# A decoder step with a new plan of stages: picks by halves of heads, keys transposed ahead, Gelu over four units and gathers three units ahead

## The chip, the core and the metric

The kernel runs on one core of one Trainium2 chip. The metric is the device time of one execution in microseconds (us). The core has five engines with queues of their own: PE (TensorE, matrix products), DVE (VectorE), ACT (ScalarE), POOL (GpSimd) and SP (SyncE, which issues plain transfers). Sixteen DMA engines move data; the gathers of this kernel are issued by POOL.

## The reference, cut to what matters

One step of a one-layer decoder for 512 prompt tokens and 8 x 4 sample tokens: a gated delta layer and a sparse attention, an output projection, and then a retrieval over 16384 experts, where the larger part of the time goes:

```python
def peer(xn, w_q, sub_keys, u, v):
    q = (xt @ w_q).reshape(t, PEER_HEADS, 2, PEER_QDIM // 2)
    s = jnp.einsum('thcd,hcnd->thcn', q, sub_keys).astype(jnp.float32)
    s1, i1 = lax.top_k(s[:, :, 0], PEER_TOPK)
    s2, i2 = lax.top_k(s[:, :, 1], PEER_TOPK)
    cand = (s1[..., :, None] + s2[..., None, :]).reshape(...)
    top, pos = lax.top_k(cand, PEER_TOPK)
    eid = jnp.take_along_axis(cand_id, pos, axis=-1)
    gate = jax.nn.softmax(top, axis=-1)
    ...
        act = jax.nn.gelu(jnp.einsum('td,thkd->thk', xb, u[eb]), approximate=False)
        return jnp.einsum('thk,thkd->td', gb * act, v[eb])
```

There are 8 heads and 16 picks of each, so 128 experts for every token; the rows of u and v have 1024 float32 values. Attention of the sample tokens reads 1024 cached positions (8 pages of 128) and a window of 512 for each of the 8 sequences.

## The kernel before, in words

The first part (masks, input projection, convolution, delta layer, keys of the prompt) runs stage by stage and is not touched. The second part begins with `attend 0`. It has two strands of work.

**Stages.** Token tiles 0 to 3 are 128 prompt tokens each, tile 4 holds the 32 sample tokens. For each tile there is an attention stage (`attend_prompt_stage`, for tile 4 `attend_sample_stage`) and a route stage (`route_stage`: output projection from `mixT`, norm, query projection, scores against the keys, then top-k on DVE by `best`, and the picks and gates). Weights for the two projections come by SP through a ring of four slots, 16 chunks of 512 KB a tile. Each stage is one block: all engines meet at its end.

**Units.** The expert work is cut into 544 units, run through by the class `Experts`: units 0 to 511 hold pick k of all 128 tokens of a tile, the last 32 those of the sample tokens, four picks at once. For a unit POOL issues a gather of 128 rows of 8 KB (`uv`, u and v side by side, 1 MB) into one of nine slots (L1784); DVE multiplies by the tokens' `xn` and sums (the dot, L1799); ACT takes the Gelu (L1844); DVE multiplies by the gates (L1809). Then the weighted v is added, in one of two ways that `on_dve` chooses: DVE adds into `hres` (L1818), or ACT makes a diagonal matrix (L1856) and PE adds up in PSUM (L1874). Of the prompt's units every third is added on DVE, of the samples' none.

Each engine's program calls `ex.dve(dve, n)`, `ex.pe(pe, n)` and so on at places within a stage's own work: do units until n is reached. `PLAN` gives for each stage the unit that it ends at; `at(share)` places the calls between. So the order is written out by hand, and what one engine does between two calls holds up units there. Step n of DVE is: the dot of unit n; the gates' product where a batch of `BATCH` units is full; the add of unit n - `A_LAG`. POOL issues the gather of unit j once unit j - 9 has been added, up to `AHEAD` units beyond the stage's end. With `BATCH` 2, `A_LAG` is 3 and `AHEAD` 5.

In route 0 and attend 0 there are no units (`PLAN` ends both at 0), since the picks of tile 0 come at the end of route 0. In the sample stage the eight sequences go in four pairs: POOL gathers the pages of both sequences, SP loads their windows, and for each sequence `fill` turns the keys on PE (12 transposes by way of PSUM, copied by ACT and DVE to `kT` and `kwT`) and forms the compressed keys and values; then come scores, selection, softmax and values.

Of the kernel before, what the change touches and what calls it, by code (L numbers as in the profile page):

```python
# [1420 lines left out]
def attend_sample_stage(nc, I, O, S, ex, n0, n1):  # L1421

    NEW = NSAMP
# [3 lines left out]
    A_USES, D_USES = 2 * NQB + 3, 2 * NQB + 2  # L1427
    LO, HI = 1, 15
    at = lambda bb, i: n0 + int((n1 - n0) * (bb + i) / GROUPS_OF)
    with ExitStack() as ctx:  # L1430
# [54 lines left out]
        def _(pe):  # L1485
            def fill(bb, b):
                i = NQB * bb + b
                ua, ud = A_USES * bb + 2 * b, D_USES * bb + 2 * b
                pe.wait_ge(page_in[b], 16 * PAGES * (bb + 1))
                pe.wait_ge(win_in[b], 16 * (bb + 1))  # L1490
                if ua:
                    pe.wait_ge(a_ok, ua)
                for n in range(4):
                    mm = pe.transpose(p_t[0][:, n, :], pages[:, b, n, 2 * P:3 * P], S.ident[:, :])
                mm.then_inc(a_mm, 1)
                if ud:
# [17 lines left out]
            def scores(bb, b):  # L1514
# [3 lines left out]
                pe.wait_ge(a_ok, A_USES * bb + 2 * b + 2)  # L1518
                pe.wait_ge(d_ok, D_USES * bb + 2 * b + 2)
# [6 lines left out]
            for bb in range(GROUPS_OF):  # L1526
# [30 lines left out]
                ex.pe(pe, at(bb, 0.65))  # L1557
                pe.wait_ge(a_ok, ua + 2)
                pe.wait_ge(d_ok, ud + 2)
                for b in range(NQB):  # L1560
# [5 lines left out]
                    for n in range(4):  # L1566
                        pe.matmul(p_o[rows, 2, :], ptw[:, n, rows], win[:, b, n, P:2 * P],
# [4 lines left out]
                ex.pe(pe, at(bb, 0.78))  # L1572
# [5 lines left out]
        def _(dve):  # L1578
# [7 lines left out]
            for bb in range(GROUPS_OF):  # L1586
                for b in range(NQB):
                    i, ud = NQB * bb + b, D_USES * bb + 2 * b
# [3 lines left out]
                    dve.tensor_copy(kT[:, 512:].rearrange("p (n c) -> p n c", c=P), p_t[1][:, :, :]).then_inc(d_ok, 1)  # L1592
                    dve.wait_ge(d_mm, ud + 2)
# [4 lines left out]
                    ex.dve(dve, at(bb, 0.25 + 0.2 * b))  # L1598
# [17 lines left out]
                ex.dve(dve, at(bb, 0.55))  # L1616
# [15 lines left out]
                ud = D_USES * bb + 2 * NQB  # L1632
# [673 lines left out]
```

## Time and profile before

| | before |
|---|---|
| median of 3 runs | 2538.97 us (2528.88 to 2549.01) |
| the profiled execution | 2555.93 us, its span 2553.9 us |
| PE busy | 1729.3 us (68%) |
| DVE busy | 1500.3 us (59%) |
| ACT busy | 491.7 us (19%) |
| POOL busy | 884.7 us (35%) |
| moved by DMA | 671.05 MB, 587.24 MB of it gathers |
| first expert gather | 722.4 us |
| first and last dot | 737.4 and 2542.5 us |

The profile is one execution, with times in us from the start of the span. Busy time is that in which an engine has an instruction at work; DMA share is the mean busy share of the 16 DMA engines in a stretch, GB/s what they moved; PEclk is the granted clock of TensorE as a share of its full speed. A wait is shown as idle time with what ended it behind an arrow (`<-`). `ex_` names tiles of the expert units, `a_` of the prompt's attention, `as_` of the samples' attention, `r_` of the route.

### The profile page before, as it was taken

Reading aid. Unit: us, or ns where it says so; the run is one execution under the profiler, and the core shown is the slowest. Engines: PE = TensorE matmul, PEld = TensorE weight load, DVE = VectorE, ACT = ScalarE, POOL = GpSimd, SP = SyncE. Lnnn points to the kernel's source line nnn. Section 1 sums busy time; section 2 is a strip of 40 time slices with the busy share of each in tenths; the row PEclk is TensorE's granted clock in tenths of the full one; section 3 lists DMA queues with packets and bytes.
Section 4 is the critical chain, followed back from the end, with each engine's and each line's share of the span. In section 5 each row is a group of like instructions: output and inputs, shape, how many; then the busy total and the mean of one; then the engine's idle time right before and its main releaser. Section 6 shows DMA issues by size and latency. Waiting matters only on the chain. (4 is left out here: it accounts for less than half of the span.)

```text
span 2553.9 us, 19586 instructions
## 1 busy us (share of the span) xinstructions
PE 1729.3 (68%) x5580; PEld 896.8 (35%) x5580; DVE 1500.3 (59%) x3542; ACT 491.7 (19%) x1236; POOL 884.7 (35%) x740
## 2 busy tenths in 40 slices
PE   6998478837347855876667767554776576766567
PEld 3566478724123322332223332222333333322121
DVE  3101644262667398673987775792746473757954
ACT  1000421021123112421123321110212121211111
POOL 0000334120024133441434442235455655533442
PEclk9999589656669877889769998866778887888679
DMA  5000100053269897998969998976898888798697
GB/s 205 22 33 3 37 1 1 5 175 107 84 250 381 333 359 268 369 409 338 361 247 417 408 420 336 376 250 254 335 392 326 353 342 340 311 365 350 219 400 329
DMA packets 116768, 671.05 MB, mean 263 GB/s; under 512 B 13951, under 2 KB 23455, under 8 KB 46966
## 3 DMA queue, kind: packets, MB, share of 16 engines
q0 software_dynamic: 83456, 587.24, 58.2%
q1 hardware_dynamic: 33206, 82.56, 9.2%
q8 instruction: 46, 0.75, 0.1%
q14 instruction: 60, 0.49, 0.0%
HBM read 662.69 MB, written 10.80 MB: 264 GB/s over the span
## 5 line engine op out<-in xcount | busy, mean ns | idle before, releaser
L1874 PE MATMUL ex_out<-ex_uv,ex_diag 128*128 128x512 f32 (+1 forms) x1488 | 860.1, 721 | 397.2 <-ACT ex_diag L1856 366.2
L1784 POOL DMA_INDIRECT ex_uv<-in_peer_uv_dram,ex_pick x544 | 711.3, 1308 | 1145.3 <-PE ex_out L1874 642.4
L1799 DVE CUSTOM_DVE_ANT_0 ex_uv<-ex_uv,ex_xn 128x1024 f32<-128x1024 f32 x544 | 658.8, 1220 | 276.7 <-DMA ex_uv<-in_peer_uv_dram,ex_pick 251.9
L1874 PEld LDWEIGHTS ex_out<-ex_uv,ex_diag 128*128 128x128 f32 (+1 forms) x1488 | 301.8, 219 | 891.0 <-ACT ex_diag L1856 571.7
L1818 DVE SCALAR_TENSOR_TENSOR ex_hres<-ex_uv,ex_w,ex_hres 128x1024 f32<-128x1024 f32 x172 | 219.8, 1278 | 0.0
L1856 ACT ACTIVATE ex_diag<-sc_ident,ex_w 128x128 f32<-128x128 f32 x340 | 133.8, 394 | 385.8 <-DVE ex_w L1809 385.6
L1844 ACT ACTIVATE ex_ge<-ex_dots 128x2 f32<-128x2 f32 x272 | 55.3, 203 | 701.6 <-DVE ex_dots L1799 701.4
L247 PE MATMUL pj_acc<-sw_w_tok,mx_mixT 128*128 128x512 f32 (+3 forms) x320 | 125.3, 552 | 0.8 <-DVE mx_mixT L196 0.8
L1974 PE MATMUL r_acc<-ex_ring,mx_mixT 128*128 128x512 f32 (+1 forms) x160 | 81.5, 669 | 36.9 <-DMA ex_ring<-in_w_o_dram 28.7
L1974 PE MATMUL r_pq<-ex_ring,r_xnT 128*128 128x512 f32 (+1 forms) x160 | 81.1, 657 | 27.6 <-DMA ex_ring<-in_peer_wq_dram 21.7
L482 POOL TENSOR_TENSOR cv_sqs<-sg_cs 128x544 f32<-128x544 f32 x8 | 13.2, 1653 | 246.5 <-ACT sg_cs L464 246.5
L247 PEld LDWEIGHTS pj_acc<-sw_w_tok,mx_mixT 128*128 128x128 f32 (+1 forms) x320 | 55.8, 176 | 67.1 <-issue 60.8
L1212 POOL DMA_INDIRECT sa_region<-in_cache_nsa_kv_dram,sa_page_row x64 | 67.0, 1048 | 20.3 <-issue 19.2
L1974 PEld LDWEIGHTS r_acc<-ex_ring,mx_mixT 128*128 128x128 f32 (+1 forms) x160 | 30.7, 198 | 87.2 <-issue 53.4
L258 PE MATMUL pj_accs<-mx_mixT,pj_w_conv 128*128 128x272 f32 x192 | 59.8, 393 | 0.0
L260 PE MATMUL pj_acc<-mx_mixT,pj_w_conv 128*128 128x272 f32 x192 | 59.7, 392 | 0.0
L206 DVE COPY sh_h_tok<-pj_acc 128x512 f32<-128x512 f32 (+3 forms) x10 | 5.7, 572 | 88.5 <-PE pj_acc L247 88.5
L1974 PEld LDWEIGHTS r_pq<-ex_ring,r_xnT 128*128 128x128 f32 (+1 forms) x160 | 29.2, 192 | 78.7 <-issue 35.7
L1293 PE MATMUL a_p_t<-sa_kcT,sa_region 128*128 128x8 f32 (+3 forms) x32 | 6.6, 350 | 72.5 <-PEq L95 72.5
L2024 DVE TENSOR_TENSOR ex_hres<-r_acc,ex_hres 128x512 f32<-128x512 f32 (+1 forms) x10 | 6.4, 684 | 78.8 <-PEq L1981 78.8
L1270 PE MATMUL a_p_s<-sa_region 64*128 64x128 f32 (+3 forms) x128 | 51.7, 536 | 0.0
L1844 ACT ACT_TABLE_LOAD x40 | 51.3, 1283 | 0.7
(452 smaller groups left out, 2128.8 us busy)
## 6 DMA issues: line engine op xcount, KB each, us to landing
ex_ring<-in_w_o_dram SPq DMA_DIRECT2D x40, 512.0 KB, 6.4
ex_ring<-in_peer_wq_dram SPq DMA_DIRECT2D x40, 512.0 KB, 4.8
ex_uv<-in_peer_uv_dram,ex_pick POOLq DMA_INDIRECT x544, 9.9
sw_w_tok<-in_w_in_dram SPq DMA_DIRECT2D x8, 912.0 KB, 12.8
pj_w_conv<-in_w_in_dram SPq DMA_DIRECT2D x3, 2048.0 KB, 7.7
as_win<-in_state_win_kv_dram SPq DMA_DIRECT2D x8, 512.0 KB, 16.2
out_dram<-in_state_win_kv_dram SPq DMA_DIRECT2D x1, 4064.0 KB
sw_x<-in_x_prompt_dram SPq DMA_DIRECT2D x4, 512.0 KB, 4.0
```

Source lines behind the costliest of these rows:

```text
L247: mm = pe.matmul(acc[j % 4][0:ROWS[m], 0:n], xnT[:, k, m * P:m * P + ROWS[m]], w_tok[:, k, c:c + n], start=(k == 0), stop=(k == KD - 1))
L258: pe.matmul(accs[j % 2][:, 0:HALF], w, xnT[:, k, HALF:TOK], start=(k == 0), stop=(k == KD - 1))
L260: mm = pe.matmul(acc[j % 4][:, 0:HALF], w, xnT[:, k, 0:HALF], start=(k == 0), stop=(k == KD - 1))
L1212: pool.indirect_dma_start(pages[:, b, n, :], None, cache, bass.IndirectOffsetOnAxis(S.page_row[:, c:c + 1], 0)).then_inc(page_in[b], 16)
L1270: pe.matmul(p_s[br][:, 0:nk], S.qT[rows, j, m * P:(m + 1) * P], S.kT[rows, br, 0:nk], start=True, stop=True).then_inc(s_mm, 1)
L1784: pool.indirect_dma_start(self.uv[:, j % SLOTS, :], None, self.I["peer_uv"], bass.IndirectOffsetOnAxis(self.pick[:, m % 2, k:k + 1], 0))\
L1799: dve.tensor_tensor_reduce(u, u, self.xn[:, m % 2, :], 1.0, 0.0, ALU.mult, ALU.add, self.dots[:, n // BATCH % 2, at:at + 1])\
L1818: dve.scalar_tensor_tensor(out=self.hres[:, m % 2, :], in0=self.uv[:, s, D_MODEL:], scalar=self.w[:, j // BATCH % 4, j % BATCH:j % BATCH + 1],
L1844: act.activation(self.ge[:, b % 2, :], self.dots[:, b % 2, :], ACT.Gelu).then_inc(self.ge_ok, 1)
L1856: act.activation(self.diag[:, i % D_SLOTS, 0:r], shape, ACT.Copy, scale=self.w[:, j // BATCH % 4, j % BATCH:j % BATCH + 1]).then_inc(self. ...
L1874: mm = pe.matmul(self.out[0:r, half, :], self.diag[:, i % D_SLOTS, 0:r], self.uv[:, s, c:c + 512], start=(j == ours[0]), stop=(j == ours[-1]))
L1974: mm = pe.matmul(out[part][0:r, :], lhsT(k), ex.ring[:, c % W_SLOTS, part * 512:part * 512 + 512], start=(k == 0), stop=(k == KD - 1))
```

## The change

- **Plan.** Units per stage: route 0 has 24 (none before), attend 1 30 (34), route 1 60 (46), attend 2 46 (51), route 2 60 (46), attend 3 60 (85), route 3 60 (46), the sample stage 130 (147), the last route 30 (45); 44 are left for the end in both.
- **Shares.** Which units DVE adds goes by the stage: every second in attends and in the sample stage, two of three in the first 30% of a route and none in the rest, every third at the end; none of tile 4.
- **Halves of heads.** A prompt tile's top-k, picks and gates are made for four heads and then for the other four, and `ready` is raised for each half. In the last route the scores are spread by DMA from 32 to 128 partitions first, so that each partition has two heads and DVE works on 4 sources in place of 16.
- **Transposed keys.** The host lays the cached keys and the window's keys out transposed (page by page), so `fill` has no transposes and copies of keys, and scores read `pages` and `win` directly. The windows come in rows of 4 KB. Page gathers of the next pair are issued in fours between units.
- **Gelu by four.** `BATCH` is 4, so one Gelu and one product with the gates serve four units; `A_LAG` becomes 5 and `AHEAD` 3, with nine slots as before.

```diff
-    for n in range(PAGES):
+    for n in some:
         c = (SEQS * bb + b) * PAGES + n
-        pool.indirect_dma_start(pages[:, b, n, :], None, cache,
+        pool.indirect_dma_start(pages[:, b, n, :], None, I["cache_rows"],
...
-                    gather_pages(pool, I, S, pages, page_in, bb, b)
-                    ex.pool(pool, at(bb, 0.1 + 0.1 * b))
-                ex.pool(pool, at(bb, 0.78))
+                    for g in range(2):
+                        gather_pages(pool, I, S, pages, page_in, bb, b, range(4 * g, 4 * g + 4))
+                        ex.pool(pool, at(bb - 1, 0.72 + 0.14 * b + 0.07 * g))
+                ex.pool(pool, at(bb, 0.65))
...
-                for n in range(4):
-                    mm = pe.transpose(p_t[0][:, n, :], win[:, b, n, 0:P], S.ident[:, :])
-                mm.then_inc(a_mm, 1)
...
-                    pe.matmul(p_s[h][rows, :], q, kT[:, 512 * h:512 * h + 512], start=True, stop=True)
-                pe.matmul(p_w[rows, :], q, kwT[:, :], start=True, stop=True)
+                    pe.matmul(p_s[h][rows, :], q, pages[:, b, 4 * h:4 * h + 4, KS:KS + P], start=True, stop=True)
+                pe.matmul(p_w[rows, :], q, win[:, b, 0:WIN], start=True, stop=True)
...
-BATCH = 2
+BATCH = 4
...
     def on_dve(self, j):
 
-        m, k = self.tile(j)
-        return m < TILES - 1 and k % D_OF < D_TAKES
+        return SHARE[j]
...
-PLAN = [("attend", 0, 0), ("route", 0, 0), ("attend", 1, 34), ("route", 1, 80), ("attend", 2, 131), ("route", 2, 177),
-        ("attend", 3, 262), ("route", 3, 308), ("sample", 4, 455), ("route", 4, 500)]
+PLAN = [("attend", 0, 0), ("route", 0, 24), ("attend", 1, 54), ("route", 1, 114), ("attend", 2, 160), ("route", 2, 220),
+        ("attend", 3, 280), ("route", 3, 340), ("sample", 4, 470), ("route", 4, 500)]
+def shares():
+    out, n0 = [], 0
+    for stage, m, n1 in PLAN + [("end", TILES, UNITS + Y_LAG)]:
+        for n in range(n0, n1):
+            takes, of = {"attend": (1, 2), "sample": (1, 2), "end": (1, 3)}.get(
+                stage, (2, 3) if n < n0 + 0.3 * (n1 - n0) else (0, 1))
+            j = n - C_LAG
+            if 0 <= j < UNITS:
+                out.append(j < SEQ and j % of < takes)
+        n0 = n1
+    return out
...
-    at = lambda share: n0 + int(share * (n1 - n0))
+    if m == 0:
+        at = lambda share: n0 + int(max(share - 0.65, 0) / 0.35 * (n1 - n0))
+    else:
+        at = lambda share: n0 + int(share * (n1 - n0))
+    heads = 2 if sample else 4
...
+            if sample:
+                dve.wait_ge(sc_in, 16 * QUADRANTS)
+                picks(0, 0.3, 1)
+            else:
+                dve.wait_ge(sc_ok, 2)
+                picks(0, 0.3, 0.65)
+                dve.wait_ge(sc_ok, 4)
+                picks(1, 0.65, 1)
```

The order of instructions shows three places. First POOL around route 0: the rows from the block of that route to the block of attend 1 (`ex_uv` are the units' slots). Before:

```order
L2121 UNCONDITIONAL_BRANCH
L1784 DMA ex_uv<-in_peer_uv_dram,ex_pick 128x2048 x5
L1912 UNCONDITIONAL_BRANCH
L94 ISA
L1255 UNCONDITIONAL_BRANCH
L1784 DMA ex_uv<-in_peer_uv_dram,ex_pick 128x2048 x34
```

After:

```order
L2127 UNCONDITIONAL_BRANCH
L1754 DMA ex_uv<-in_peer_uv_dram,ex_pick 128x2048 x27
L1903 UNCONDITIONAL_BRANCH
L94 ISA
L1253 UNCONDITIONAL_BRANCH
L1754 DMA ex_uv<-in_peer_uv_dram,ex_pick 128x2048 x30
```

In route 0 stood the five gathers that run ahead; now 27 stand there, 24 units and three ahead.

Second, DVE in the top-k of route 3 (L1799 and L1769 are the dots, L1818 the adds, the `ex_w` rows the product with the gates). Before:

```order
L2057 MATCH_REPLACE r_big<-r_val,r_big 128x128 x16
L1799 ISA ex_uv,ex_dots<-ex_uv,ex_xn 128x1024
L1799 ISA ex_dots 128x1
L1799 ISA ex_uv,ex_dots<-ex_uv,ex_xn 128x1024
L1799 ISA ex_dots 128x1
L1809 TENSOR_TENSOR ex_w<-ex_ge,ex_gate 128x2
L1818 SCALAR_TENSOR_TENSOR ex_hres<-ex_uv,ex_w,ex_hres 128x1024
L2048 MAX r_val<-r_big 128x8 x16
```

After:

```order
L2050 MATCH_REPLACE r_big<-r_val,r_big 128x128 x8
L2040 MAX r_val<-r_big 128x8 x8
L2045 MAX_INDEX r_where<-r_val,r_big 128x8 x8
L1769 ISA ex_uv,ex_dots<-ex_uv,ex_xn 128x1024
L1769 ISA ex_dots 128x1
L1769 ISA ex_uv,ex_dots<-ex_uv,ex_xn 128x1024
L1769 ISA ex_dots 128x1
L1779 TENSOR_TENSOR ex_w<-ex_ge,ex_gate 128x4
L1769 ISA ex_uv,ex_dots<-ex_uv,ex_xn 128x1024
L1769 ISA ex_dots 128x1
```

A step over 16 sources (`x16`) with units between it and the next has become one over 8, three of them follow each other without units between, no add stands there any more, and the product with the gates takes four units.

Third, POOL in the sample stage (`sa_region` holds the cache pages, eight gathers a sequence). Before:

```order
L1212 DMA sa_region<-in_cache_nsa_kv_dram,sa_page_row 128x512 x8
L1784 DMA ex_uv<-in_peer_uv_dram,ex_pick 128x2048 x3
L1212 DMA sa_region<-in_cache_nsa_kv_dram,sa_page_row 128x512 x8
L1784 DMA ex_uv<-in_peer_uv_dram,ex_pick 128x2048 x25
L1212 DMA sa_region<-in_cache_nsa_kv_dram,sa_page_row 128x512 x8
L1784 DMA ex_uv<-in_peer_uv_dram,ex_pick 128x2048 x12
```

After:

```order
L1210 DMA sa_region<-in_cache_rows_dram,sa_page_row 128x512 x16
L1754 DMA ex_uv<-in_peer_uv_dram,ex_pick 128x2048 x21
L1210 DMA sa_region<-in_cache_rows_dram,sa_page_row 128x512 x4
L1754 DMA ex_uv<-in_peer_uv_dram,ex_pick 128x2048 x2
L1210 DMA sa_region<-in_cache_rows_dram,sa_page_row 128x512 x4
L1754 DMA ex_uv<-in_peer_uv_dram,ex_pick 128x2048 x2
```

Both sequences of the first pair now come ahead of any unit's gather, and the pages of the next pair come in fours, with two gathers of units between.

## Rows read from the trace of the kernel before

**Rows 1.** Windows by stage: start:end, length, each engine's busy time, PEclk, DMA share, GB/s.
```profile
737.40:826.30 88.90, 63.12 (x208) 32.40 (x206) 67.11 (x147) 39.57 (x89) 35.42 (x30) 0.88 0.95 378
826.30:1011.20 184.90, 122.59 (x253) 49.36 (x254) 134.59 (x363) 30.23 (x77) 54.67 (x47) 0.78 0.85 322
1011.20:1145.80 134.60, 104.76 (x312) 49.70 (x310) 97.91 (x197) 47.75 (x109) 61.99 (x50) 0.89 0.97 383
1145.80:1332.50 186.70, 118.63 (x249) 47.98 (x250) 136.96 (x364) 30.36 (x77) 59.85 (x47) 0.80 0.85 325
1332.50:1552.50 220.00, 159.70 (x452) 71.95 (x450) 158.46 (x292) 61.15 (x150) 99.55 (x84) 0.91 0.97 399
1552.50:1724.60 172.10, 109.89 (x232) 43.05 (x232) 131.72 (x348) 25.90 (x69) 56.69 (x46) 0.81 0.84 316
1724.60:2250.70 526.10, 350.30 (x1136) 176.16 (x1136) 290.95 (x580) 92.86 (x243) 291.47 (x212) 0.80 0.85 335
2250.70:2429.90 179.20, 110.44 (x232) 36.99 (x233) 128.51 (x345) 24.93 (x68) 64.08 (x45) 0.78 0.79 303
2429.90:2553.90 124.00, 87.59 (x168) 21.91 (x168) 64.34 (x118) 16.19 (x63) 45.97 (x39) 0.88 0.89 364
```

**Rows 2.** The same view, the third route in two parts.
```profile
1552.50:1629.00 76.50, 57.56 (x160) 24.80 (x160) 37.08 (x75) 13.54 (x33) 22.49 (x19) 0.96 0.90 339
1629.00:1724.60 95.60, 52.32 (x72) 18.26 (x72) 94.64 (x273) 12.37 (x36) 34.20 (x28) 0.70 0.79 299
```

**Rows 3.** One line (gathers): duration min/median/max, first and last start; then landing.
```profile
L1784 POOL DMA_INDIRECT ex_uv<-in_peer_uv_dram,ex_pick x544: 932/938/8436, 722.4 to 2528.9; - x182
...
DMA to landing us min/median/max: 5.3/9.9/17.2
```

**Rows 4.** Groups of instructions: count, busy us, mean ns, idle before, releaser.
```profile
L1799 DVE CUSTOM_DVE_ANT_0 ex_uv<-ex_uv,ex_xn 128x1024 f32<-128x1024 f32 x544 | 658.8, 1220 | 276.7 <-DMA ex_uv<-in_peer_uv_dram,ex_pick 251.9 <-PEq L95 19.2 <-issue 2.7
...
L1818 DVE SCALAR_TENSOR_TENSOR ex_hres<-ex_uv,ex_w,ex_hres 128x1024 f32<-128x1024 f32 x172 | 219.8, 1278 | 0.0
...
L1809 DVE TENSOR_TENSOR ex_w<-ex_ge,ex_gate 128x2 f32<-128x2 f32 x272 | 42.1, 155 | 6.9 <-ACT ex_ge L1844 6.9
```

**Rows 5.** Timeline of DVE in route 0: start, length, [idle before <-releaser].
```profile
668.36 0.88 DVE L2048 MAX8 r_val<-r_big 128x8 f32<-128x128 f32 x4 [3.46 <-ACT r_big L2115]
...
721.80 0.29 DVE L2091 TENSOR_TENSOR ex_pick<-r_eid 128x128 uint32<-128x128 f32 x1
```

**Rows 6.** Timeline of DVE at stage borders and in route 3.
```profile
1319.42 1.27 DVE L1818 SCALAR_TENSOR_TENSOR ex_hres<-ex_uv,ex_w,ex_hres 128x1024 f32<-128x1024 f32 x1
...
1332.53 1.22 DVE L1799 CUSTOM_DVE_ANT_0 ex_uv<-ex_uv,ex_xn 128x1024 f32<-128x1024 f32 x1
...
1552.52 1.23 DVE L1799 CUSTOM_DVE_ANT_0 ex_uv<-ex_uv,ex_xn 128x1024 f32<-128x1024 f32 x1 [7.85 <-PEq L95]
...
1575.72 1.29 DVE L2024 TENSOR_TENSOR ex_hres<-r_acc,ex_hres 128x512 f32<-128x512 f32 x2 [16.00 <-PEq L1981]
```

**Rows 7.** Waits: engine, line, waited for; us in total, times, longest.
```profile
DVE a_pt L1354 <- ACT a_pt L1407: 42.6, 22, 5.7
```

**Rows 8.** Timeline of DVE in the sample stage.
```profile
1792.24 0.28 DVE L1596 COPY as_vc<-as_p_t 32x128 f32<-32x128 f32 x1 [7.22 <-PE as_p_t L1510]
...
1818.91 0.18 DVE L1619 TENSOR_REDUCE as_score<-as_p_no 64x16 f32<-64x32 f32 x1
...
1827.68 1.20 DVE L1799 CUSTOM_DVE_ANT_0 ex_uv<-ex_uv,ex_xn 128x1024 f32<-128x1024 f32 x1
```

**Rows 9.** Page group of the cache gathers; timeline of POOL, two long gathers.
```profile
L1212 POOL DMA_INDIRECT sa_region<-in_cache_nsa_kv_dram,sa_page_row x64 | 67.0, 1048 | 20.3 <-issue 19.2
...
1757.52 6.80 POOL L1784 DMA_INDIRECT ex_uv<-in_peer_uv_dram,ex_pick  x1 [0.30 <-issue]
...
2417.56 6.68 POOL L1784 DMA_INDIRECT ex_uv<-in_peer_uv_dram,ex_pick  x1 [7.40 <-PE ex_out L1874]
```

**Rows 10.** Timeline of PE behind the last dot.
```profile
2544.19 5.34 PE L1874 MATMUL ex_out<-ex_uv,ex_diag 128*32 128x512 f32 x12 [0.60 <-ACT ex_diag L1856]
```

More of the change, by code:

```diff
@@ L1566, in _ @@
                     for n in range(4):
-                        pe.matmul(p_o[rows, 2, :], ptw[:, n, rows], win[:, b, n, P:2 * P],
+                        pe.matmul(p_o[rows, 2, :], ptw[:, n, rows], win[:, b, WIN + n * P:WIN + (n + 1) * P],
                                   start=(n == 0), stop=False)
@@ L2041, in _, with best @@
             dve.tensor_copy(qT[:, 4:8, 0:r], tp[1][:, :, 0:r]).then_inc(qT_ok, 1)
-            ex.dve(dve, at(0.4))
-            def best(vals, n, src, places, since, until):
-                share = lambda i: at(since + (until - since) * i / 5)
-                for i0, lo in ((0, 0), (3, 8)):
+            ex.dve(dve, at(0.3))
+            shape = [P, heads, TOPK, TOPK]
+            def best(vals, n, src, places, at3):
+                for lo in (0, 8):
                     for i in range(n):
@@ L2049, in best @@
                     step(last)
-                    ex.dve(dve, share(i0 + 1))
+                    if lo == 0:
+                        ex.dve(dve, at3(0))
                     for i in range(n):
@@ L2076, in _ @@
-            step(dve.tensor_tensor(gate, top[0:r, :, :], top[0:r, :, 0:1].to_broadcast([r, PEERS, TOPK]), ALU.subtract))
-            dve.sem_inc(top_ok, 1)
-            step(dve.tensor_scalar(half[0:r, 0, :, :], pos[0:r, :, :], 4, None, ALU.logical_shift_right))
-            step(dve.tensor_scalar(half[0:r, 1, :, :], pos[0:r, :, :], TOPK - 1, None, ALU.bitwise_and))
-            step(dve.tensor_copy(halff[0:r, :, :, :], half[0:r, :, :, :]))
-            for c in range(2):
-                step(dve.tensor_tensor(cand[0:r], halff[0:r, c, :, :].unsqueeze(3).to_broadcast(shape),
-                                       S.index16[0:r, :].unsqueeze(1).unsqueeze(1).to_broadcast(shape), ALU.is_equal))
-                step(dve.tensor_tensor(cand[0:r], cand[0:r], wf[0:r, c, :, :].unsqueeze(2).to_broadcast(shape), ALU.mult))
-                step(dve.tensor_reduce(eid[0:r, c, :, :], cand[0:r], AX.X, ALU.add))
-                ex.dve(dve, at(0.85 + 0.05 * c))
@@ L2115, in _ @@
                     act.activation(scs[0:r, 4 * n:4 * n + 4, c, :], psc[n][c][0:r, :, :], ACT.Copy).then_inc(sc_ok, 1)
-            ex.act(act, at(0.8))
-            act.wait_ge(top_ok, 1)
-            act.activation(gate, gate, ACT.Exp).then_inc(exp_ok, 1)
+            for g in range(1 if sample else 2):
+                ex.act(act, at(0.82 if sample else (0.56, 0.92)[g]))
+                act.wait_ge(top_ok, g + 1)
+                gate = ex.gate[:, par, heads * TOPK * g:heads * TOPK * (g + 1)]
+                act.activation(gate, gate, ACT.Exp).then_inc(exp_ok, 1)
             ex.act(act, n1)
@@ L2295 @@
                 peer_keysT=_np.transpose(inputs['peer_subkeys'][0], (1, 3, 0, 2)).reshape(P, PEERS * KEYS))
+    rows = _np.array(inputs['cache_nsa_kv'][0]).reshape(-1, P, 4 * P)
+    rows[:, :, 2 * P:3 * P] = _np.swapaxes(rows[:, :, 2 * P:3 * P], 1, 2).copy()
+    laid['cache_rows'] = rows.reshape(-1, 4 * P)
+    win = inputs['state_win_kv'][0].reshape(DEC_BATCH, WIN, 2, P)
+    laid['win_rows'] = _np.concatenate([_np.swapaxes(win[:, :, 0], 1, 2), _np.swapaxes(
+        win[:, :, 1].reshape(DEC_BATCH, 4, P, P), 1, 2).reshape(DEC_BATCH, P, WIN)], axis=2)
     for name in _INS:
```

207 lines of the change are left out of this document (96 added, 111 removed).

## The prediction

> **What bounds the kernel now.** I read the stage windows first [rows 1]. From the first expert dot at 737.4 us to the end the kernel walks through 544 expert units (a 1 MB gather, a dot on DVE, a weighted add on DVE or PE). Attend stages and the end stage move 364 to 399 GB/s, with a DMA share of 0.97 in two of the attends: 134.6 us for 51 units and 220.0 us for 85. Busy time over units gives 134.6 x 0.97 / 51 = 2.56 us and 220.0 x 0.97 / 85 = 2.51 us; I take 2.55 us of DMA per unit. The route stages show 0.84 or 0.85 and 0.79, the sample stage 0.85. So DMA bounds the attends, and something else holds it up in the routes and the sample stage. Second, the third route in halves [rows 2]: in its last 95.6 us DVE is busy for 94.64 us (top-k and units), and the DMA share is 0.79. There DVE is the bound. In its first 76.5 us DVE is half idle; it waits 16.00 us in one piece for the output projection [rows 6]. Third, the gathers themselves: from issue to landing at least 5.3 us, 9.9 in the median [rows 3].
>
> To compare stages I subtract from each its DMA work. A unit is 2.55 us; a route also brings 8.4 MB of weights and about 1 MB of residual rows, 9.4 MB / 411 GB/s (399 / 0.97) = 23 us; the sample stage 21 MB of pages and windows, 51 us. What is left is unused:
>
> first attend 88.9 - 34 x 2.55 = 2; route 1: 184.9 - 46 x 2.55 - 23 = 45; attend 2: 5; route 2: 46; attend 3: 3; route 3: 32; sample 526.1 - 147 x 2.55 - 51 = 100; last route 179.2 - 45 x 2.55 - 23 = 41; end 124.0 - 43 x 2.55 = 14. Together 288 us. The change can win only from these, and from an earlier start.
>
> **The lead.** A gather of unit j needs the slot of unit j-9. Before, DVE adds unit j-9 at step j-6, so a gather stands issued five units ahead, after the change at step j-4, three ahead. If DMA is the bound (a dot each 2.6 us) and DVE pauses, no slot comes free. The pause is free of charge up to lead x 2.6 - 5.3: 13.1 - 5.3 = 7.8 us before, 7.9 - 5.3 = 2.5 us after; these come from [rows 1, 3]. A pause of more than 7.8 us then costs 5.3 us more than before, one between 2.5 and 7.8 us what it has over 2.5. In the last 70% of a route no unit is added on DVE, and PE frees slots while DVE is at top-k, so there I charge nothing. The skill has the price of such a gather too: the Trainium skill, "DMA: Bandwidth & Descriptors", section "Anatomy of one DMA — SWDGE (gpsimd) path", gives about 2.0 us plus bytes over 436 GB/s, an estimate of 4.4 us for 1 MiB; the trace never shows less than 5.3. By the page the free pause would be 3.4 us and the attends below some 6 us cheaper.
>
> **The change, part by part** (us against before; span 2553.9).
>
> 1. Start. Top-k of route 0 runs from 668.36 to 722.1, 54 us [rows 5], and the first gather follows at 722.4 [rows 3]. With halves of heads the first picks are out after half of it plus fixed costs of the smaller instructions, about 28 us: at 696. DMA starts 26 us earlier, and stays fed: the other half of top-k (28) and 24 dots of 1.22 us [rows 4] are 57 us of DVE, against 61 of DMA. **-26.**
>
> 2. Routes 1 to 3 take 60 units instead of 46. First 30%, 18 units: before 76.5 us [rows 2]; DVE now adds 12 instead of 6 (6 x 1.28 = 8 us, into its idle 39), PE loses six units (it was at the projections), and the two long waits (16.00 us and its like) are covered by weights in flight and three gathers instead of five: I put 2 us on each. 81. Last 70%, 42 units: DVE needs 55 for top-k and 42 x 1.26 = 53, so 108; DMA 42 x 2.55 = 107. Two streams of one length that hand over in chunks of 1.6 to 5.8 us don't mesh; I add 10% (bounds: 0% and 20%): 118. A route is 199 for 176 of DMA work, 23 unused. The pause at the head of the next attend (1320.7 to 1332.5 [rows 6]) adds 11 in routes 1 and 2 as it does now. 34 + 34 + 23 against 45 + 46 + 32: **-32.** PE takes all 42 units; it was 52.32 us busy for 18 of them at a granted clock of 0.70 [rows 2], overlapped records, so 122 at the same clock as an upper bound: not a cost in the sum, but in a rival.
>
> 3. Attends (30, 46, 60 units, half of them added on DVE). DVE's load: attend 3 had 158.46 us busy; with 25 dots of 1.22 us less and two adds of 1.28 us more that is 131 in some 170. It fits, with a fifth to spare. What isn't free any more are its waits: for turned scores 42.6 us in 22 times, up to 5.7 [rows 7]. Of these I charge 40%, 17 us, over three attends (bounds: nothing, and all 42.6). The pause at the end of attend 3 (7.85 waited, 9.0 in all [rows 6]) costs 5 more, and that at the head of attend 1, which lay before the first unit, 5. **+27.**
>
> 4. Sample stage, 130 units instead of 147. Keys come transposed, so each of eight fills loses 12 transposes, three copies and the waits between them. DVE's wait behind a fill was 7.22 us [rows 8] after the copy; what stays are 32 matmul records of that length in all, which PE can begin while DVE is at units: -20 over the stage. Page gathers: 64, (67.0 + 20.3) / 64 = 1.36 us each [rows 9] for 0.26 MB, 190 GB/s, half of the full rate, for 87 us. Those of the first pair of sequences go out in one block now, beside two windows and three gathers in flight; the other 48 in fours between units, behind the value matmuls of the pair before: -25 of some 43 lost. Against it the lead: DVE's selection pause, 1819.0 to 1827.68 [rows 8], is 8.7 us, four times 5.3, and small ones 1 each: +25. And the first fill, where POOL's order holds 16 page gathers with no unit between: DVE gets one pair instead of two waits, -5. **-25**, 75 of 100 unused.
>
> 5. Last route, 30 units. Scores are spread over 128 partitions, so DVE's top-k goes from 16 sources to 4: some 17 us instead of 55. Prologue with 9 units 61, spread by DMA 8, then 21 units at DMA's pace with some margin, 56: 125, less 99 of DMA work: 26 against 41, **-15.**
>
> 6. End and tail: Gelu by four leaves two more units behind the last dot; 12 matmul records (three units) took 5.34 us [rows 10]: **+3.** In DVE's work Gelu by four saves 136 instructions of 155 ns [rows 4], 21 us of busy time over the kernel, part of which I counted in 1.26 per unit.
>
> Sum: -26 - 32 + 27 - 25 - 15 + 3 = **-68** on the profiled execution (2555.93 us, 0.7% above the median of the runs shown). On the median 2538.97 that is 2471.
>
> **The rivals.** About 1% is what a measurement of this kernel can tell from no change, so "faster" is under 2514 and "slower" over 2564.
>
> *The lead costs nothing.* Pauses shrink as PE carries fewer units in the attends, and the units landed are worked off as fast. Then +27 and +25 go, and the 4 in the prologues x 3: -132, **2407**. For it: attends at 0.97 with waits of 5.7 us; against it: those waits lay within 7.8.
>
> *The lead takes the gain.* All of 42.6 in the attends (+25 on mine), 20% instead of 10% in the routes (+11 x 3, which is also what PE costs if it stays at a low clock there), sample pauses uncovered at PE's value matmuls, two per pair (+3 x 8): +82, **2553**, no change.
>
> *Issue is locked out* (slower). POOL's gather took 0.938 us in the median, but 6.80 at 1757.52 [rows 9], where DVE ran dots and adds without a break after a pause; the longest was 8.436 [rows 3]. With three units of lead such an issue, 5.9 over the median, lies bare. If each of the some 45 pauses in the attends, prologues and sample stage is followed by one and the half isn't covered, 45 x 2.9 = +130: **2601**; it decides from about 32 such issues on. So far 12 of 544 took 3 us or more, the first at 1757.52, the last at 2417.56, all but two of them in the sample stage. The Trainium skill, "SBUF — State Buffer", section "Who interferes with whom", says that a DVE instruction with two SBUF inputs and a GpSimd one that reads SBUF exclude each other for a whole instruction; the trace agrees in that sample stretch only, and not in the attends, where the same dots run.
>
> **How the numbers follow.** My sum 0.43 (2435 to 2510), free lead 0.24 (2380 to 2435), gain taken 0.21 (2510 to 2564), locked out 0.12. The range 2395 to 2555 leaves out about a third of the free lead's case and the slower one. Faster by over 1%: 0.43 + 0.24, 0.67; same 0.21; slower 0.12.
>
> **What would show it.** First gather near 696 us, first dot near 703. Routes near 199 us with a DMA share near 0.88 and DVE close to 0.9; if a route takes 176 the meshing was free. Attends: a DMA share of 0.97 speaks for the free lead, 0.90 for my sum, under 0.87 for the gain taken. Sample stage near 457 us. Gathers over 3 us: about 20 in my sum, 40 and more if issue is locked out. Wrong from the start would be a top-k half that takes 40 us instead of 28.

## The result: slower by 0.7%, and where the gain went

The changed kernel takes 2568.34 us in the median of 20 runs (2548.39 to 2577.1), the kernel before 2549.76 in the median of its 20: a ratio of 1.0074, with a 95% interval of 1.0049 to 1.0098. The forecast was 2471, its range 2395 to 2555. It had been worked out on the 2538.97 us of three runs; its gain of 68 us on the median of 20 would be 2482. The profiled execution spans 2570.6 us, 16.7 more than before.

The stages of the changed kernel, as windows of its trace (start:end, length, busy us of each engine, PEclk, DMA share, GB/s): route 0, attend 1, route 1, attend 2, route 2, attend 3, route 3, sample stage, last route, end.

```profile
706.60:789.80 83.20, 46.62 (x85) 19.73 (x86) 60.87 (x175) 12.66 (x34) 27.01 (x24) 0.71 0.86 337
789.80:876.50 86.70, 60.09 (x188) 31.03 (x186) 66.60 (x134) 30.93 (x70) 35.62 (x29) 0.81 0.91 341
876.50:1088.50 212.00, 149.76 (x321) 63.07 (x322) 150.81 (x396) 36.76 (x90) 70.00 (x61) 0.82 0.90 348
1088.50:1225.00 136.50, 85.11 (x268) 42.37 (x266) 100.07 (x179) 41.09 (x86) 56.28 (x45) 0.83 0.91 345
1225.00:1437.90 212.90, 148.64 (x321) 61.07 (x322) 151.68 (x397) 35.42 (x88) 68.97 (x61) 0.86 0.90 346
1437.90:1615.70 177.80, 116.60 (x344) 56.55 (x342) 128.42 (x217) 47.96 (x97) 75.10 (x59) 0.79 0.89 343
1615.70:1821.10 205.40, 141.50 (x299) 58.59 (x300) 147.60 (x381) 31.43 (x79) 66.79 (x59) 0.83 0.90 343
1821.10:2305.90 484.80, 285.19 (x914) 141.30 (x912) 283.74 (x512) 63.92 (x154) 236.92 (x196) 0.73 0.85 329
2305.90:2431.30 125.40, 91.09 (x208) 31.07 (x208) 63.04 (x147) 19.18 (x47) 37.57 (x31) 0.83 0.82 311
2431.30:2570.60 139.30, 90.51 (x172) 24.58 (x172) 64.68 (x108) 13.89 (x54) 48.69 (x41) 0.86 0.82 323
```

The same subtraction as ahead of the prediction (2.55 us of DMA for a unit, 23 us for a route's weights, 51 for the sample stage's pages and windows) gives the unused DMA time of each stage: attend 2, say, 136.5 - 46 x 2.55 = 19, where it was 5 [rows 1]. The table has it in us, and beside it the first experiment (the same kernel with the Gelu by two units, and with that a lead of five; the lead is the number of units that a gather is issued ahead of its dot), by the same stages of its own trace; in brackets the difference to before:

| | before | forecast | after | Gelu by two, lead five |
|---|---|---|---|---|
| first dot | 737.4 | -26 | 706.6 (-31) | 690.1 (-47) |
| route 0, 24 units | none | 0 | 22 | 15 |
| three attends | 10 | +27 | 54 (+44) | 10 (0) |
| routes 1 to 3 | 123 | -32 | 102 (-21) | 61 (-62) |
| sample stage | 100 | -25 | 102 (+2) | 62 (-38) |
| last route | 41 | -15 | 26 (-15) | 27 (-14) |
| end and tail | 14 | +3 | 30 (+15) | 12 (-2) |
| sum of the unused | 288 | | 336 | 187 |

So the earlier start came, and the last route's gain. Everything else came out worse than forecast, by sums of which a lead of five units takes back most. 336 - 187, some 150 us, is the price of the short lead. The columns differ by 16 us more at the first dot; that isn't the change, nor the lead. The stretch from 305 us to attend 0, which no kernel here touches, took 284.9 us at a granted clock of 0.71 in the profile of after and 269.3 us at 0.78 in the other; a run with a lead of three that follows below (seven slots) has 0.78 there too.

The waits of the changed kernel (engine, line, waited for; us in total, times, longest):

```profile
POOL ex_uv L1754 <- PE ex_out L1844: 659.8, 239, 21.8
...
DVE ex_uv L1769 <- DMA ex_uv<-in_peer_uv_dram,ex_pick: 385.9, 242, 14.9
...
POOL ex_uv L1754 <- DVE ex_hres L1788: 347.4, 122, 27.4
...
ACT ex_diag L1826 <- DVE ex_w L1779: 284.1, 108, 25.7
...
DVE a_pt L1352 <- ACT a_pt L1405: 30.8, 17, 4.8
```

Dots wait 385.9 us for their gathers, where they waited 251.9 [rows 4]; POOL waits for slots to come free, 659.8 us for PE's adds and 347.4 us for DVE's, and ACT waits 284.1 us for the product with the gates. The wait for turned scores, on which the forecast had put 40% of 42.6 us [rows 7], became smaller (30.8), while the attends' cost came out higher.

### The profile page after: what moved, and what is told of

It is laid out like the page before. It is cut to its first block and busy times, and to the rows that moved or that the text cites. A ratio compares the mean times of both kernels' runs of the same rounds, so it can differ in the third digit from the quotient of the medians.

```text
span 2570.6 us, 18532 instructions
## 1 busy us (share of the span) xinstructions
PE 1715.3 (67%) x5440; PEld 895.1 (35%) x5440; DVE 1480.6 (58%) x3333; ACT 454.3 (18%) x1083; POOL 834.0 (32%) x740
## 5 line engine op out<-in xcount | busy, mean ns | idle before, releaser
L1844 PE MATMUL ex_out<-ex_uv,ex_diag 128*128 128x512 f32 (+1 forms) x1444 | 848.6, 740 | 482.4 <-ACT ex_diag L1826 452.4
L1754 POOL DMA_INDIRECT ex_uv<-in_peer_uv_dram,ex_pick x544 | 663.3, 1219 | 1209.1 <-PE ex_out L1844 659.8
L1769 DVE CUSTOM_DVE_ANT_0 ex_uv<-ex_uv,ex_xn 128x1024 f32<-128x1024 f32 x544 | 661.1, 1222 | 401.6 <-DMA ex_uv<-in_peer_uv_dram,ex_pick 385.9
L1844 PEld LDWEIGHTS ex_out<-ex_uv,ex_diag 128*128 128x128 f32 (+1 forms) x1444 | 307.4, 226 | 959.7 <-ACT ex_diag L1826 592.2
L1788 DVE SCALAR_TENSOR_TENSOR ex_hres<-ex_uv,ex_w,ex_hres 128x1024 f32<-128x1024 f32 x183 | 234.0, 1279 | 0.0
L1814 ACT ACTIVATE ex_ge<-ex_dots 128x4 f32<-128x4 f32 x136 | 27.9, 205 | 850.2 <-DVE ex_dots L1769 850.1
L1826 ACT ACTIVATE ex_diag<-sc_ident,ex_w 128x128 f32<-128x128 f32 x329 | 121.3, 391 | 273.2 <-DVE ex_w L1779 270.8
L1964 PE MATMUL r_pq<-ex_ring,r_xnT 128*128 128x512 f32 (+1 forms) x160 | 88.0, 707 | 22.5 <-DMA ex_ring<-in_peer_wq_dram 12.0
L1964 PE MATMUL r_acc<-ex_ring,mx_mixT 128*128 128x512 f32 (+1 forms) x160 | 82.7, 677 | 25.8 <-DMA ex_ring<-in_w_o_dram 13.5
L1210 POOL DMA_INDIRECT sa_region<-in_cache_rows_dram,sa_page_row x64 | 64.3, 1004 | 21.2 <-issue 19.2
L1285 PE MATMUL a_p_o<-sa_region,a_pt 128*128 128x64 f32 x320 | 46.7, 295 | 3.0 <-DVE a_pt L1352 1.6
```

What stands on the lines that cost most here:

```text
L1210: pool.indirect_dma_start(pages[:, b, n, :], None, I["cache_rows"], bass.IndirectOffsetOnAxis(S.page_row[:, c:c + 1], 0)).then_inc(page_in ...
L1754: pool.indirect_dma_start(self.uv[:, j % SLOTS, :], None, self.I["peer_uv"], bass.IndirectOffsetOnAxis(self.pick[:, m % 2, k:k + 1], 0))\
L1769: dve.tensor_tensor_reduce(u, u, self.xn[:, m % 2, :], 1.0, 0.0, ALU.mult, ALU.add, self.dots[:, n // BATCH % 2, at:at + 1])\
L1788: dve.scalar_tensor_tensor(out=self.hres[:, m % 2, :], in0=self.uv[:, s, D_MODEL:], scalar=self.w[:, j // BATCH % 4, j % BATCH:j % BATCH + 1],
L1814: act.activation(self.ge[:, b % 2, :], self.dots[:, b % 2, :], ACT.Gelu).then_inc(self.ge_ok, 1)
L1826: act.activation(self.diag[:, i % D_SLOTS, 0:r], shape, ACT.Copy, scale=self.w[:, j // BATCH % 4, j % BATCH:j % BATCH + 1]).then_inc(self. ...
```

## Experiments

**Is it the lead?** First the whole change with the Gelu by two, then the kernel before with the Gelu by four, then the change with the Gelu by two in seven slots (a lead of three again), then the Gelu by four in ten slots (a lead of four).

```diff
-BATCH = 4
+BATCH = 2
```

> The changed kernel with the Gelu by two units again, so that gathers run five units ahead; everything else of the change stays. If the lead of three is what took the gain (my theory), unused DMA time falls in all stages at once: route 0 from 22 to under 10 us, the three attends from 54 to under 15, the sample stage by 20 or more; about 70 us less than the changed kernel, near 2495 us (0.98 of before). If the new shares and the top-k by halves are at fault (rival), attends and routes stay as they are and the time stays within 15 us of 2568, or rises by the 136 more products with the gates.

Measured: 2409.86 us, ratio 0.9455 (0.9408 to 0.9502). The lead costs 158 us by the medians, more than twice the 70 that even this expectation said, and the change with a lead of five is worth 140. Four of its windows (attend 2, attend 3, sample stage, end):

```profile
1046.70:1168.60 121.90, 82.15 (x268) 41.80 (x266) 99.35 (x190) 42.63 (x96) 57.83 (x45) 0.88 0.94 374
...
1371.80:1524.10 152.30, 104.48 (x344) 51.50 (x342) 127.95 (x232) 48.56 (x110) 75.16 (x59) 0.89 0.96 396
...
1711.70:2156.10 444.40, 271.38 (x913) 134.79 (x912) 284.07 (x545) 67.50 (x188) 254.55 (x196) 0.79 0.90 355
...
2282.70:2404.50 121.80, 83.58 (x168) 20.14 (x168) 64.36 (x118) 16.10 (x63) 43.64 (x39) 0.94 0.90 367
```

The columns to compare are length and GB/s: attend 2 takes 121.9 us at 374 GB/s instead of 136.5 at 345, attend 3 152.3 at 396 instead of 177.8 at 343. In attend 3 the DMA share goes from 0.89 to 0.96, by 8%, while GB/s rise by 15%. The waits of this kernel:

```profile
POOL ex_uv L1754 <- PE ex_out L1844: 602.6, 236, 25.8
...
ACT ex_diag L1826 <- DVE ex_w L1779: 238.8, 109, 6.8
...
POOL ex_uv L1754 <- DVE ex_hres L1788: 220.1, 102, 9.2
...
DVE ex_uv L1769 <- DMA ex_uv<-in_peer_uv_dram,ex_pick: 179.2, 117, 5.4
```

The dots wait less than half as long as in the changed kernel. POOL waits 220.1 us for DVE's adds instead of 347.4, and 602.6 us for PE's instead of 659.8.

In the kernel before:

```diff
-BATCH = 2
+BATCH = 4
...
-PLAN = [("attend", 0, 0), ("route", 0, 0), ("attend", 1, 34), ("route", 1, 80), ("attend", 2, 131), ("route", 2, 177),
+PLAN = [("attend", 0, 0), ("route", 0, 0), ("attend", 1, 34), ("route", 1, 80), ("attend", 2, 134), ("route", 2, 177),
```

> The kernel before with the Gelu by four units and a lead of three, and nothing else of the change (attend 2 ends at unit 134 in place of 131, which the longer lag asks for). If the lead is at fault: attends fall from a DMA share of 0.97 to about 0.90 and the end stage from 0.98 to 0.92, some 60 us more than before, near 2610 us. If the lead costs only together with the new shares (rival): within 15 us of before.

Measured: 2671.76 us, ratio 1.0471 (1.04 to 1.0541). The lead costs the kernel before 122 us, twice the 60 that were expected, without any other part of the change. So it needs neither the new shares nor top-k by halves. DMA's share fell less than expected: attends 2 and 3 stand at 0.93, not 0.90, at 361 and 363 GB/s where they had 383 and 399 [rows 1].

In the changed kernel again:

```diff
-BATCH = 4
+BATCH = 2
...
-SLOTS, D_SLOTS = 9, 4
+SLOTS, D_SLOTS = 7, 4
```

> The changed kernel with the Gelu by two and seven slots in place of nine: again three units ahead, but slots come free in pairs and not in fours. If the lead as such is at fault: no faster than the changed kernel, 2568 us or more. If it is that slots come free in fours (rival): well under it, near the time of the same kernel with nine slots.

Measured: 2585.16 us, ratio 1.0159 (1.0099 to 1.0219). Slots that come free in pairs are no help: with three units of lead it is no faster than the changed kernel. So it isn't that slots come free in fours.

```diff
-SLOTS, D_SLOTS = 9, 4
+SLOTS, D_SLOTS = 10, 4
...
-        cand = a.sb("cand", [P, heads, TOPK, TOPK])
+        cand = xnT[:, :, :].rearrange("p a b -> p (a b)")[:, 0:heads * TOPK * TOPK]\
+            .rearrange("p (h a b) -> p h a b", h=heads, a=TOPK)
...
-        oc = a.sb("oc", [P, 3, NH, HD])
+        oc = a.sb("oc", [P, 3 if nt < 4 else 2, NH, HD])
```

> The changed kernel with ten slots (the candidates of top-k lie in the place of xnT, and one part of the prompt attention's sums in that of old scores, to make room): Gelu by four and a lead of four. If the lead is at fault, a third to a half of what five units of lead bring back: 25 to 40 us less than the changed kernel, near 2535 us, attends at a DMA share of 0.93 to 0.95. If it is the shares or the top-k by halves: no change within 10 us.

Measured: 2425.22 us, ratio 0.9504 (0.9452 to 0.9555). One slot more brings back 143 us, not 25 to 40. The direction was right and the size was far off, which says that the price of the lead isn't proportional to it.

**Why so steep?** The traces tell for each gather when it was issued, when its last part landed, and how many others had not landed yet when it was issued. From the records of before and after (544 gathers each), worked out one by one, the median landing time (two gathers of before and one of after had six others in flight and are left out):

| others in flight | 0 | 1 | 2 | 3 | 4 | 5 |
|---|---|---|---|---|---|---|
| before: gathers | 26 | 81 | 108 | 110 | 131 | 86 |
| before: landing, us | 6.2 | 6.8 | 8.0 | 9.7 | 11.9 | 13.4 |
| after: gathers | 31 | 72 | 219 | 200 | 18 | 3 |
| after: landing, us | 6.1 | 6.9 | 8.3 | 9.1 | 11.3 | 13.5 |

Landing time over the gathers then in flight (the others and the gather itself) is the time for a unit that such a state allows: in the row of before 6.2, 3.4, 2.7, 2.4, 2.4, 2.2 us. DMA's own pace of 2.55 us needs four at once, and a lead of three seldom allows more: 522 of after's 544 gathers had at most three others in flight, 325 of before's. At the same number in flight a gather lands about as fast in both kernels, so DMA itself didn't get slower; there were fewer gathers to work on. In attend 3, 10% of the gathers of before were issued with two others or fewer in flight, and 60% of after's. The next two runs put that to the test from either side: a lead of four and of six, both with the Gelu by two; the second has ten slots, with the room made as above.

```diff
-BATCH = 4
+BATCH = 2
...
-SLOTS, D_SLOTS = 9, 4
+SLOTS, D_SLOTS = 8, 4
```

> The changed kernel with the Gelu by two and eight slots: a lead of four, slots free in pairs. In the traces so far a gather lands 6.0 us after its issue when none is in flight, 6.9 with one, 8.2 with two, 9.3 with three, 11.5 with four; over the gathers then in flight that is 6.0, 3.5, 2.7, 2.3 us a unit, against 2.5 that DMA needs. So three units ahead can't feed DMA even without a pause, and four just can. By this theory (landing time by gathers in flight) lead four is over the step: within 25 us of the ten-slot kernel with the Gelu by four (2425), 2415 to 2450. If instead the time is lost to pauses of DVE that a lead covers in proportion (rival, the picture of the prediction), it lies half way between three units (2585) and five (2410): near 2500.

> The changed kernel with the Gelu by two and ten slots, a lead of six. By landing times, four in flight already feed DMA, so a sixth unit covers only long pauses: 0 to 20 us under 2410. If lead pays in proportion (rival): 60 us or more under 2410.

Measured: eight slots 2455.85 us, ratio 0.9662 (0.9583 to 0.974); ten slots 2381.11 us, ratio 0.9352 (0.9295 to 0.9409). With the Gelu by two the ladder is:

| lead (slots) | 3 (7) | 4 (8) | 5 (9) | 6 (10) |
|---|---|---|---|---|
| ratio to before | 1.0159 | 0.9662 | 0.9455 | 0.9352 |
| dots wait for gathers, us | 384.5 | 241.9 | 179.2 | 149.5 |

The steps are 5.0, 2.1 and 1.0%: the first costs most, as landing times say, but four units are no flat top. Eight slots came out 6 us above the range that the theory gave, but 44 us under its rival; a lead of six paid 29 us, more than the theory's 0 to 20 and less than half of the rival's 60. What is gained beyond the fourth unit may be what the prediction had in mind, pauses that a lead covers; that was not separated. Nor is the lead all that counts: at the same lead the Gelu by four is the faster one (1.0074 against 1.0159 with three units, 0.9504 against 0.9662 with four), and whether its fewer instructions or its two more slots do that was not separated either.

**Where did the lead go?** In the changed kernel the product with the gates stands behind the next batch's first dot. Its timeline in the end stage (start, length, engine, line, operation; the idle time before it and what ended it):

```profile
2513.86 1.22 DVE L1769 CUSTOM_DVE_ANT_0 ex_uv<-ex_uv,ex_xn 128x1024 f32<-128x1024 f32 x1 [1.26 <-DMA ex_uv<-in_peer_uv_dram,ex_pick]
...
2515.12 0.20 ACT L1814 ACTIVATE ex_ge<-ex_dots 128x4 f32<-128x4 f32 x1 [6.66 <-DVE ex_dots L1769]
...
2516.69 1.22 DVE L1769 CUSTOM_DVE_ANT_0 ex_uv<-ex_uv,ex_xn 128x1024 f32<-128x1024 f32 x1 [1.60 <-DMA ex_uv<-in_peer_uv_dram,ex_pick]
...
2517.84 0.15 DVE L1779 TENSOR_TENSOR ex_w<-ex_ge,ex_gate 128x4 f32<-128x4 f32 x1
2518.03 0.74 ACT L1826 ACTIVATE ex_diag<-ex_spread,ex_w 128x32 f32<-128x32 f32 x3 [2.49 <-DVE ex_w L1779]
```

The Gelu of four units starts at 2515.12 and takes 0.20 us. Its product comes at 2517.84: DVE first does the dot of 2516.69, which waited 1.60 us for its gather. ACT, which makes the diagonals for PE, waited 2.49 us for it and starts at 2518.03. For 2.5 us four units hold their slots with their Gelu done, while the gather of a fifth is waited for and its dot is done. Over all 136 batches that pause between the Gelu's end and the product is 3.15 us in the mean (2.23 in the median): more than one unit of DMA. So the product was put right behind the fourth dot, and the lags made shorter to match (by one step; that of a tile's closing addition, `Y_LAG`, by three), with nine slots and the Gelu by four as they are:

```diff
-W_LAG, D_LAG, C_LAG = 1, BATCH, BATCH + 1
-A_LAG, Y_LAG, AHEAD = C_LAG, C_LAG + 3, SLOTS - C_LAG - 1
+W_LAG, D_LAG, C_LAG = 0, BATCH - 1, BATCH
+A_LAG, Y_LAG, AHEAD = C_LAG, C_LAG + 1, SLOTS - C_LAG - 1
```

> The changed kernel, still the Gelu by four and nine slots, but the product with the gates stands right behind the fourth dot and not behind the next batch's first, and all lags are one shorter (4, 3 and 4): gathers run four units ahead. If the lead decides and not the number of slots: near the ten-slot kernel, 2425 us, with some 0.5 to 1 us on DVE for each of 136 waits for the Gelu, half of them hidden: 2430 to 2490. If the tenth slot or the batch as such decides (rival): within 30 us of 2568.

Measured: 2420.32 us, ratio 0.9512 (0.9454 to 0.957), just as with the tenth slot and 10 us under the range expected. With the Gelu by four it is the lead that counts, not the slot. Its timeline at a like place, and its waits:

```profile
2365.54 1.23 DVE L1769 CUSTOM_DVE_ANT_0 ex_uv<-ex_uv,ex_xn 128x1024 f32<-128x1024 f32 x1 [1.26 <-DMA ex_uv<-in_peer_uv_dram,ex_pick]
...
2366.81 0.21 ACT L1814 ACTIVATE ex_ge<-ex_dots 128x4 f32<-128x4 f32 x1 [7.90 <-DVE ex_dots L1769]
2367.05 0.16 DVE L1779 TENSOR_TENSOR ex_w<-ex_ge,ex_gate 128x4 f32<-128x4 f32 x1 [0.28 <-ACT ex_ge L1814]
2367.24 0.96 ACT L1826 ACTIVATE ex_diag<-ex_spread,ex_w 128x32 f32<-128x32 f32 x4 [0.23 <-DVE ex_w L1779]
```

```profile
POOL ex_uv L1754 <- DVE ex_hres L1788: 308.9, 127, 9.0
...
DVE ex_uv L1769 <- DMA ex_uv<-in_peer_uv_dram,ex_pick: 213.7, 155, 5.0
...
DVE ex_w L1779 <- ACT ex_ge L1814: 42.5, 136, 2.4
...
ACT ex_diag L1826 <- DVE ex_w L1779: 26.2, 114, 0.2
```

DVE now waits for every Gelu, 0.27 or 0.28 us here and 42.5 us in all. In return the dots wait 213.7 us for their gathers instead of 385.9, and ACT 26.2 us for the product instead of 284.1.

**The shares, alone.** The change with the Gelu by two, and every third unit on DVE again.

```diff
-BATCH = 4
+BATCH = 2
...
-            takes, of = {"attend": (1, 2), "sample": (1, 2), "end": (1, 3)}.get(
-                stage, (2, 3) if n < n0 + 0.3 * (n1 - n0) else (0, 1))
+            takes, of = 1, 3
...
-                out.append(j < SEQ and j % of < takes)
+                out.append(j < SEQ and j % P % of < takes)
```

> The changed kernel with the Gelu by two, but again every third of a prompt tile's units added on DVE, in all stages. If the shares by stage are worth something in the routes, where DVE has top-k: each of three routes adds 14 more units of 1.28 us on DVE in its last 70%, some 15 us a route, and attends gain nothing: 2440 to 2465 us. If not (rival: PE's turn is as dear as DVE's): within 12 us of 2410.

Measured: 2442.45 us, ratio 0.96 (0.9542 to 0.9657), against 0.9455, and within the expectation: the shares by stage are worth about 1.5%, 37 us by the ratios, once gathers keep up.

**How far does it go?** The early product with ten slots and the Gelu by four (lead five), with ten slots and the Gelu by two (seven), with nine and by two (six), and on the kernel before (six). The edits are those above, put together.

> The changed kernel with the Gelu by four, its product with the gates right behind the fourth dot, and ten slots: a lead of five. By the ladder measured with the Gelu by two (lead four to five: 2 per cent less), 0.93 of before, near 2365 us. If it is the number of slots and not the lead that counts (rival): as the ten-slot kernel with a lead of four, 2425 us.

> The Gelu by two, its product right behind the second dot, ten slots: a lead of seven. Lead beyond six should bring half a per cent; against it DVE now waits for 272 Gelus in place of 136 at 0.31 us each (42.5 us for 136 in the run with the Gelu by four), 85 us, of which the third that lies in the routes is bare, 25 us: 2385 to 2405 us, no better than six with the later product (2381). If lead still paid in proportion (rival): 2340 to 2360.

> The same with nine slots: a lead of six. 1 per cent for the sixth unit against some 25 us for the waits: 2400 to 2420 us, as with the Gelu by two and a lead of five (2410). If lead alone decides (rival): as with ten slots and a lead of six, 2381.

> The kernel before with the product with the gates right behind the second dot, and a lead of six in place of five; nothing of the change. Its routes are bound by DVE at top-k, which an earlier gather doesn't help, and its attends already stand at a DMA share of 0.97: within 20 us of before, 2530 to 2570. If the kernel before was short of lead as well (rival): 30 us or more under it, and then part of what the change wins could have been had without it.

| | lead | us | ratio (interval) | dots wait for gathers, us |
|---|---|---|---|---|
| Gelu by four, ten slots | 5 | 2408.07 | 0.9436 (0.9393 to 0.9479) | 170.1 |
| Gelu by two, ten slots | 7 | 2382.08 | 0.9333 (0.929 to 0.9376) | 88.6 |
| Gelu by two, nine slots | 6 | 2384.17 | 0.9348 (0.9321 to 0.9375) | 105.8 |
| kernel before, Gelu by two | 6 | 2520.33 | 0.988 (0.9851 to 0.9909) | 89.4 |

The first was expected 43 us lower, and is a miss: with the Gelu by four the step from a lead of four to five brings 0.8%, not 2. The third is a miss too, to the better: the 25 us that it charged for bare waits for the Gelu don't show in the time, though DVE does wait 89.4 us for them in all, and the lead decides as the rival said (2381). The second says that the seventh unit brings nothing more that can be told. The fourth goes to its rival, if narrowly: by the ratio 31 us are gained, and the kernel before was short of lead as well. Its dots waited 251.9 us [rows 4], and 30 us of what the change can win were to be had without it.

The changed kernel with the Gelu by two and the product right behind the second dot, in nine slots, is 6.5% faster than before and 7% faster than the changed kernel, and needs no more slots than they have.

## Why the prediction was wrong, step by step

**The lead** is the step that failed. It said: free of charge up to lead x 2.6 - 5.3 us, so 2.5 us after the change, and only a longer pause costs. The 5.3 is the least landing time of 544 [rows 3], that of a gather which has DMA to itself. A gather that two others run beside lands after 8.0 us, in the same trace. With that the formula reads 7.9 - 8.0: nothing is left, and by this sum three units ahead can't hold DMA's pace even without a pause. The median of 9.9 us stood in the same row, and was not asked what it meant. The Trainium skill, "SBUF — State Buffer", section "The DMA setup-cost knee (why "@ 1 MiB" ≠ asymptote)", says that every transfer pays a fixed time of about 2 us, most of it latency of completion. The trace agrees that there is a fixed part: 5.3 us alone, counted from the start of POOL's issue, are 2.8 more than the some 2.5 of a unit in a full stream, and the issue itself is 0.93 of them [rows 3].

The terms that hung on it: the attends were forecast at +27 and measured at +44. Route 0 "stays fed" was put at 0 and measured at 22, of which 15 stay with a lead of five and aren't the lead's. "I charge nothing" was said of a route's last part, where after and the run with a lead of five differ by 29 us over the three routes (41 with their first parts). The sample stage had +25 for pauses, and differs by 40 between those two runs; the end had nothing, and differs by 17. Together the forecast held some 64 us for the lead (27, 25 and 4 for each of three prologues). Measured are 150.

The landing times of the end stage, where there is nothing but units, show it without any pause of a stage (line of the gathers in that stretch: duration, starts; then issue to landing). Here is after, and below it the Gelu by two with nine slots.

```profile
L1754 POOL DMA_INDIRECT ex_uv<-in_peer_uv_dram,ex_pick x41: 933/938/1934, 2430.9 to 2544.9; - x41
...
DMA to landing us min/median/max: 5.7/8.9/11.9
```

```profile
L1754 POOL DMA_INDIRECT ex_uv<-in_peer_uv_dram,ex_pick x39: 933/936/1950, 2283.2 to 2379.5; - x39
...
DMA to landing us min/median/max: 5.5/12.8/14.0
```

A gather lands in 8.9 us instead of 12.8. Yet the stage is the slower one, 139.3 us against 121.8 for its 43 units and the tail: short landing times here are the sign of a queue that runs dry.

**Start**: right. Half of top-k takes 29 us, forecast 28:

```profile
671.37 0.87 DVE L2040 MAX8 r_val<-r_big 128x8 f32<-128x128 f32 x4 [2.48 <-ACT r_big L2119]
...
700.21 0.22 DVE L2087 TENSOR_TENSOR ex_pick<-r_eid 128x64 uint32<-128x64 f32 x1
...
700.73 1.17 POOL L1754 DMA_INDIRECT ex_uv<-in_peer_uv_dram,ex_pick  x1 [112.52 <-DVE ex_pick L2087]
```

First gather at 700.7 us (forecast 696), first dot at 706.6 (703).

**Routes**: the times are right in the parts, to some 4%. Forecast were 81 us for the first 18 units and 118 for the other 42, with 11 more at the next attend's head in routes 1 and 2: 619 us in all. Measured are 212.0, 212.9 and 205.4, or 630. The last part of route 1 by the windows of after:

```profile
960.90:1088.50 127.60, 94.69 (x183) 37.59 (x183) 108.23 (x329) 25.60 (x66) 49.17 (x42) 0.83 0.92 364
```

Forecast there were 108 us of DVE work and 129 us of time, head included; measured are 108.23 and 127.6. DVE's busy share is 0.85 in this part (the forecast's "close to 0.9"), and 0.71 over the whole route. With a lead of five the last parts take 122.8, 122.3 and 109.6 us instead of 127.6, 133.0 and 122.9: less the 11 us of a head that is 112 us at most, so the chunks cost 4% over DVE's 108 at most and not 10%. The lead, put at nothing, filled the rest: that the last parts came out near the forecast is in part luck.

**Sample stage**: 457 us forecast, 484.8 measured, 444.4 with a lead of five. Without the charge of 25 for the lead the forecast was 432. With a lead of five 38 us of that gain are there (62 unused instead of 100, where the forecast without its charge had 50), and in the changed kernel the lead took them. How much of it comes from transposed keys, from pages in fours or from the new shares was not tried.

**Last route**: right, 125.4 us against 125. **End**: +3 forecast for two more units behind the last dot; +15 measured, and -2 with a lead of five, so it was the lead here too.

**The rivals.** "The lead takes the gain" (2553 us, 0.21) came nearest to the 2568 measured, but by another way than its pauses. "The lead costs nothing" named 2407, and the run with a lead of five took 2410: the sum of the other terms was about right. In part that is luck, for the terms are off both ways: against that rival route 0 came out 15 us worse and the sample stage 12 worse, routes 1 to 3 18 better, and the first dot 21 earlier, 13 of them from the stages ahead of route 0's top-k, which the change doesn't touch. "Issue is locked out" has no part in it:

```profile
L1754 POOL DMA_INDIRECT ex_uv<-in_peer_uv_dram,ex_pick x544: 932/938/5170, 700.7 to 2544.9; - x182
```

The longest gather took 5.2 us, 8.4 before [rows 3], and 5 of 544 took over 3 us, where there were 12 before and the forecast's own sum had some 20. The DMA share of 0.90 in the attends, named as the sign of the forecast sum, came out at 0.89 to 0.91 and was a bad sign: the share of the poorly fed DMA fell less than its rate, in attend 3 by 8% against 14%.

What stays open: with a lead of three the granted clock of TensorE is lower too (from the first dot to the end 0.80, with five 0.85), and slower weighted adds on PE would free slots later. How much of the 150 us is that was not separated.

## What to carry to other kernels

Before buffers are given a longer hold, work out from the trace how many transfers have to be in flight: landing time by the number in flight, over that number, must come under the time that a unit has; the least landing time is the wrong one to use. Here that sum gave four, and a fifth and a sixth unit of lead still brought 2 and 1%. Look for what a finished buffer waits for: here a 0.16 us product stood behind an operation that waited for the next transfer, and one line moved it. A change that wins in five places can be undone by one number; try that number alone before the rest is judged.

## What was not expected of the hardware

One gather of 1 MB takes 5.3 us or more from issue to landing, about twice the 2.55 us of DMA that a unit costs. With three others in flight it takes 9.7 us, which for four together is 2.4 us each: only from there on does DMA keep its pace. DMA's busy share isn't its rate: in attend 3 it read 0.97 at 399 GB/s before [rows 1], and 0.89 at 343 GB/s after; 8% less share, 14% less rate.
